# A seven-product scheme for pairs of gate/up units in six of eight feed-forwards

### Which function is being tuned?

```python
def swiglu(x, w13, w2):
    gate, up = jnp.split(x @ w13, 2, axis=-1)
    return (jax.nn.silu(gate) * up) @ w2

x = layer_norm(ALPHA * x + 0.5 * swiglu(x, ffn1_w13[i], ffn1_w2[i]), ln_g[i, 0], ln_b[i, 0])
...
x = layer_norm(ALPHA * x + 0.5 * swiglu(x, ffn2_w13[i], ffn2_w2[i]), ln_g[i, 2], ln_b[i, 2])
```

### What does the change do?

For two neighbouring units and all 256 tokens, the gate/up work is a 2 x 2 by 2 x 2 block product: 8 block products before, 7 in the Winograd form of Strassen's scheme after. Three pairs (units 2 and 3, 5 and 6, 8 and 9) are so treated in six feed-forwards; the first and the last are not. The sums of token blocks are made once in each feed-forward (`row_forms`, `row_lows`), those of weight blocks before each pair (`form_1` to `form_4`, the third in place of a raw block); the outputs are put together from the products by VectorE. The weight ring has six slots in place of five, and DMA scratch is cut to make room.

```diff
-SLOTS = 5
-HELD = 4
+SLOTS = 6
+HELD = SLOTS - 1
+PAIRED = (2, 5, 8)
...
+def ffn_order(pairs):
+    order = [("up", 0, 0), ("up", 0, 1)]
+    for i in range(1, FIT):
+        if i - 1 in pairs:
+            continue
+        if i in pairs:
+            order += [("up", i + 1, 0), ("up", i, 0), ("up", i, 1), ("up", i + 1, 1), ("down", i - 1, 0), ("down", i, 0)]
+        else:
+            order += [("up", i, 0), ("up", i, 1), ("down", i - 1, 0)]
+    return order + [("down", FIT - 1, 0)]
...
-        ahead.append(len(free) - 2)
+        ahead.append(len(free) - 3)
```

ScalarE's list, unit before a pair and the pair:

```diff
                     for i in range(FIT):
...
+                        if i + 1 in pairs:
+                            split_hi(act, A(i + 2))
+                            form_high(pairs.index(i + 1), 2, form_2h, form_2)
...
+                            silu(i, t, ps[:, 4 + t, 0:256])
...
+                        if i + 1 in pairs:
+                            form_high(pairs.index(i + 1), 1, form_1h, form_1)
...
+                        gated_high(i)
+                        if i == 0 and pairs:
+                            act.wait_ge(sem("rows_made"), b("rows_made", 0) + 1)
+                            act.activation(rows_h[:, :, :, :], rows_s[:, :, :, :], ACT.Copy).then_inc(sem("rows_hi"), 1)
```

VectorE's list:

```diff
+                    def row_forms():
+                        first, second_ = xT[:, 0:4, :], xT[:, 4:8, :]
+                        r0, r1 = slice(0, P), slice(P, 2 * P)
+                        ch.link(tt(rows_s[:, 0], first[:, :, r1], second_[:, :, r1], ALU.add))
+                        ch.link(tt(rows_s[:, 2], first[:, :, r0], first[:, :, r1], ALU.subtract))
+                        ch.wait()
+                        ch.step(tt(rows_s[:, 1], rows_s[:, 0], first[:, :, r0], ALU.subtract))
+                        tt(rows_s[:, 3], second_[:, :, r0], rows_s[:, 1], ALU.subtract).then_inc(sem("rows_made"), 1)
+
+                    def row_lows():
+                        dve.wait_ge(sem("rows_hi"), b("rows_hi", 0) + 1)
+                        tt(rows_l[:, :, :, :], rows_s[:, :, :, :], rows_h[:, :, :, :].bitcast(F32), ALU.subtract).then_inc(sem("rows_lo"), 1)
+
+                    def before_pair(q):
+                        n, v, made = pairs.index(q), A(q + 1), b("form_made", 0)
+                        landed(dve, v)
+                        landed(dve, v + 1)
+                        tt(form_1[:, :], raw_of(v + 1), raw_of(v), ALU.subtract).then_inc(sem("form_made"), 1)
+                        split_lo(dve, v)
+                        landed(dve, v + 2)
+                        dve.wait_ge(sem("form_made"), made + 4 * n + 1)
+                        tt(form_2[:, :], raw_of(v + 2), form_1[:, :], ALU.subtract).then_inc(sem("form_made"), 1)
+                        gate_rows(q - 1, 0, ps[:, 4, 256:512])
+                        tt(raw_of(v + 1), raw_of(v + 2), raw_of(v + 1), ALU.subtract).then_inc(sem("form_made"), 1)
+                        gate_rows(q - 1, 1, ps[:, 5, 256:512])
+                        form_low(n, 1, form_2l, form_2, form_2h)
+                        form_low(n, 2, form_1l, form_1, form_1h)
+                        gated_low(q - 1)
...
+                        if i == 1 and pairs:
+                            row_lows()
+                        if i + 1 in pairs:
+                            before_pair(i + 1)
+                            continue
...
+                        if i == 0 and pairs:
+                            row_forms()
```

Within a pair VectorE also makes the fourth weight form, its low part, and five sums of 128 x 512 from the products. TensorE's list for a pair:

```diff
+                        used(product(4, rows_of(0, 0), hi(v), lo(v), True))
+                        product(5, form_of(1), form_2h, form_2l, True).then_inc(sem("form_used"), 1)
+                        product(7, form_of(0), form_1h, form_1l, True).then_inc(sem("form_used"), 1)
+                        used(product(5, form_of(2), hi(v + 1), lo(v + 1), True))
+                        used(product(7, form_of(3), hi(v + 2), lo(v + 2), False))
+                        used(product(4, rows_of(1, 0), hi(v + 3), lo(v + 3), False))
+                        product(5, rows_of(1, 1), form_4h, form_4l, True).then_inc(sem("form_used"), 1)
+                        for j in (q, q + 1):
+                            dn_ready(j - 1)
+                            for t in range(NT):
+                                dn(j - 1, t, 0)
+                            gturn(j)
+                            for t in range(NT):
+                                last = dn(j - 1, t, 1)
+                            used(last)
```

More of the change, by code:

```diff
@@ L105, with pairs_of @@
 }
+def pairs_of(layer, w):
+    return () if (layer, w) in ((0, 0), (DEPTH - 1, 1)) else PAIRED
+def ffn_order(pairs):
[8 more added lines that the diff above has]
+    return order + [("down", FIT - 1, 0)]
 def stages_plan():
@@ L112, in stages_plan @@
         mix = ("dsa", "fox", "mla", "dsa")[layer]
-        plan.append(dict(kind="ffn", w=0, layer=layer, units=3 * FIT))
+        plan.append(dict(kind="ffn", w=0, layer=layer, units=3 * FIT, pairs=pairs_of(layer, 0)))
         plan.append(dict(kind="norm", g=3 * layer, eps=4 * LN_EPS, c=ALPHA))
@@ L126, in stages_plan @@
         plan.append(dict(kind="norm", g=3 * layer + 1, eps=LN_EPS, c=2 * ALPHA))
-        plan.append(dict(kind="ffn", w=1, layer=layer, units=3 * FIT))
+        plan.append(dict(kind="ffn", w=1, layer=layer, units=3 * FIT, pairs=pairs_of(layer, 1)))
         if layer < DEPTH - 1:
@@ L154, in stages_plan @@
             made.update(xt_act=2, xh_half=2, xt_half=2)
+        if st["kind"] == "ffn":
+            n = len(st["pairs"])
+            made.update(h0_done=FIT - 2 * n, rows_made=min(n, 1), rows_hi=min(n, 1), rows_lo=min(n, 1), form_made=4 * n, form_hi=3 * n,
+                        form_lo=3 * n, form_used=3 * n, term_kept=2 * n, term_sum=2 * n, block_made=3 * n)
         if "lift" in st:
@@ L268, in build @@
         sines = nc.alloc_sbuf_tensor_at("sines", [P, 2 * W], F32, offset=weights_at + 4 * HELD * W)
+        xT_at = nc.sbuf_base
         xT = sb("xT", [P, KT, S])
@@ L271, in build @@
         xl = sb("xl", [P, KT, S], F32R)
+        cx_at = nc.sbuf_base
         cx = sb("cx", [P, KT, S])
+        oh_at = nc.sbuf_base
         oh = sb("oh", [P, KT, S], F32R)
+        ol_at = nc.sbuf_base
         ol = sb("ol", [P, KT, S], F32R)
+        xn_at = nc.sbuf_base
         xn = sb("xn", [P, NT, DM])
@@ L277, in build @@
         gt = sb("gt", [P, 2, S])
+        heads_at = nc.sbuf_base
         qk_tm = sb("qk_tm", [P, 2 * NT * 4 * MD])
@@ L314, in build @@
         m8 = sb("m8", [P, 2, 8])
+        bh_at = nc.sbuf_base
         bh = sb("bh", [P, 4, S], F32R)
@@ L325, in build @@
         kr = sb("kr", [P, NT, RP])
+        form_1 = nc.alloc_sbuf_tensor_at("form_1", [P, W], F32, offset=heads_at)
+        form_1l = nc.alloc_sbuf_tensor_at("form_1l", [P, W], F32R, offset=heads_at)
+        form_1h = nc.alloc_sbuf_tensor_at("form_1h", [P, W], F32R, offset=heads_at + 4 * W)
+        form_2 = nc.alloc_sbuf_tensor_at("form_2", [P, W], F32, offset=heads_at + 8 * W)
+        form_4l = nc.alloc_sbuf_tensor_at("form_4l", [P, W], F32R, offset=heads_at + 8 * W)
+        form_2h = nc.alloc_sbuf_tensor_at("form_2h", [P, W], F32R, offset=heads_at + 12 * W)
+        form_2l = nc.alloc_sbuf_tensor_at("form_2l", [P, W], F32R, offset=cx_at)
+        form_4h = nc.alloc_sbuf_tensor_at("form_4h", [P, W], F32R, offset=xT_at)
+        rows_s = nc.alloc_sbuf_tensor_at("rows_s", [P, 4, 4, P], F32, offset=xn_at)
+        rows_l = nc.alloc_sbuf_tensor_at("rows_l", [P, 4, 4, P], F32R, offset=xn_at)
+        rows_h = nc.alloc_sbuf_tensor_at("rows_h", [P, 4, 4, P], F32R, offset=bh_at)
+        term = [nc.alloc_sbuf_tensor_at(f"term{n}", [P, 512], F32, offset=(oh_at, ol_at)[n // 2] + 16 * S + 2048 * (n % 2)) for n in range(4)]
         zf = gt[:, 0, 0:3 * NT * NH].rearrange("p (n t h) -> p n t h", n=3, t=NT)
@@ L533, in sources @@
                 w2 = a["ffn1_w2" if st["w"] == 0 else "ffn2_w2"][L].rearrange(rows, p=P)
[L534 to L538, removed]
+                for what, i, m in ffn_order(st["pairs"]):
+                    if what == "up":
+                        out_.append(w13[:, 4 * m:4 * m + 4, :, 256 * i:256 * i + 256])
+                    else:
+                        out_.append(w2[:, 2 * i:2 * i + 2, :])
             if kind == "index":
@@ L602, in build, with ffn_units, whole, landed @@
                                                                        for u, src in enumerate(units)])
-        def ffn_units(u):
-            return (lambda i: u + max(3 * i - 1, 0)), (lambda i: u + min(3 * i + 4, 3 * FIT - 1))
+        def ffn_units(st):
+            order = ffn_order(st["pairs"])
+            return (lambda i: st["u"] + order.index(("up", i, 0))), (lambda i: st["u"] + order.index(("down", i, 0)))
+        def whole(st, i):
+            return sum(j not in st["pairs"] and j - 1 not in st["pairs"] for j in range(i + 1))
+        def landed(eng, u):
+            eng.wait_ge(sem(f"loaded{slot[u]}"), 16 * nth[u])
```

(167 more changed lines are left out.)

### Where does the old version spend its time?

The page is one execution under the profiler, slowest core; times in us unless marked ns, Lnnn a source line. Parts: engine busy times, 40 slices in busy tenths (PEclk is TensorE's granted clock), DMA queues, the critical chain, the costliest instruction groups (busy, mean ns, idle before and its releaser), DMA issues. The chain is left out here.

```text
span 2507.2 us, 32781 instructions
## 1 busy us (share of the span) xinstructions
PE 2454.2 (98%) x13239; PEld 2066.9 (82%) x13239; DVE 1515.6 (60%) x2174; ACT 1184.2 (47%) x1505; POOL 421.2 (17%) x463
## 2 busy tenths in 40 slices
PE   9999999999999999999989999999999998999999
PEld 7888878888888888888877888888878877898998
DVE  5556674464455744644666456446765667897554
ACT  5444554454454544444455444445554445444442
POOL 0002310000001100000231000002249702680000
PEclk9999999999999999999999999999999999999999
DMA  7655446556554455556425555555445542335553
GB/s 246 192 192 159 135 143 193 185 171 192 191 164 139 136 187 189 178 185 187 147 85 168 185 189 180 185 185 163 145 135 185 186 150 89 114 128 193 178 191 126
DMA packets 313943, 418.09 MB, mean 167 GB/s; under 512 B 18762, under 2 KB 271043, under 8 KB 313795
## 3 DMA queue, kind: packets, MB, share of 16 engines
q1 hardware_dynamic: 313794, 416.01, 51.5%
HBM read 414.92 MB, written 1.05 MB: 166 GB/s over the span
## 5 line engine op out<-in xcount | busy, mean ns | idle before, releaser
L487 DVE TENSOR_TENSOR wlo<-raw,whi 128x2048 fp32r<-128x2048 f32 (+1 forms) x388 | 902.1, 2330 | 590.8 <-ACT whi L479 589.9
L479 ACT ACTIVATE whi<-raw 128x2048 fp32r<-128x2048 f32 (+1 forms) x393 | 741.8, 1893 | 462.5 <-DMA raw<-in_ffn_w_dram 401.1
L634 PE MATMUL ps<-whi,xh 128*128 128x512 f32 (+1 forms) x1799 | 678.8, 377 | 7.5 <-DVE wlo L1524 2.2
L636 PE MATMUL ps<-whi,xl 128*128 128x512 f32 (+1 forms) x1799 | 671.4, 373 | 0.0
L635 PE MATMUL ps<-wlo,xh 128*128 128x512 f32 (+1 forms) x1799 | 671.2, 373 | 0.0
L634 PEld LDWEIGHTS ps<-whi,xh 128*128 128x128 f32 x1799 | 339.0, 188 | 73.2 <-issue 11.6
L636 PEld LDWEIGHTS ps<-whi,xl 128*128 128x128 f32 x1799 | 339.0, 188 | 59.9
L635 PEld LDWEIGHTS ps<-wlo,xh 128*128 128x128 f32 x1799 | 339.3, 189 | 57.7
L634 PE MATMUL ps<-whi,oh 128*128 128x512 f32 x944 | 380.0, 403 | 0.0
L636 PE MATMUL ps<-whi,ol 128*128 128x512 f32 x944 | 369.1, 391 | 0.0
L635 PE MATMUL ps<-wlo,oh 128*128 128x512 f32 x944 | 367.9, 390 | 0.0
(11 more groups left out here) (364 smaller groups left out, 2738.3 us busy)
## 6 DMA issues: line engine op xcount, KB each, us to landing
raw<-in_ffn_w_dram SPq DMA_DIRECT2D x350, 512.0 KB, 4.8
raw<-in_ffn_w_dram SPq DMA_DIRECT2D x88, 1024.0 KB, 4.9
raw<-in_w_ff_dram SPq DMA_DIRECT2D x32, 1024.0 KB, 5.2
raw<-in_w_out_dram SPq DMA_DIRECT2D x20, 1024.0 KB, 4.9
raw<-in_w_in_dram SPq DMA_DIRECT2D x20, 1024.0 KB, 5.2
raw<-in_dsa_w_in_dram SPq DMA_DIRECT2D x32, 512.0 KB, 4.8
raw<-in_dsa_w_in_dram SPq DMA_DIRECT2D x12, 1024.0 KB, 5.1
raw<-in_fox_w_in_dram SPq DMA_DIRECT2D x16, 512.0 KB, 5.0
```

Of the source, the lines that this page charges most:

```text
L479: act.activation(hi(u)[:, 0:w], raw[:, (slot[u] + 1) % SLOTS, 0:w], ACT.Copy).then_inc(sem("hi_ready"), 1)
L487: dve.tensor_tensor(lo(u)[:, 0:w], raw[:, (slot[u] + 1) % SLOTS, 0:w], hi(u)[:, 0:w].bitcast(F32), ALU.subtract).then_inc(sem("lo_ready"), 1)
L634: pe.matmul(o, ah, bh, start=start, stop=False, skip_group_check=True)
L636: return pe.matmul(o, al, bh, start=False, stop=stop, skip_group_check=True)
```

### What were the times without the change?

| what | before |
|---|---|
| median time, 3 runs | 2507.85 us (2507.78 to 2508.29) |
| span of the profiled execution | 2507.2 us |
| TensorE matmul busy | 2454.2 us (98%) |
| VectorE busy | 1515.6 us (60%) |
| ScalarE busy | 1184.2 us (47%) |
| GpSimd busy | 421.2 us (17%) |
| mean granted TensorE clock | 0.996 |
| HBM read | 414.92 MB, 166 GB/s over the span |
| inside a feed-forward, 450 to 500 us: TensorE / VectorE / ScalarE busy | 50.00 / 24.41 / 21.03 us of 50 |

### What was expected?

The prediction took TensorE to bound each feed-forward: the first pair's 7.9 us loss less two gains of 2.2 us gave +3.5 us, +21 us for six. It expected 2529 us, between 2506 and 2548 us.

### What happened to the run time?

New time over old: 1.0118, so slower.

The changed kernel takes 2537.01 us (2536.23 to 2537.53, 4 runs) against 2507.82 us before: ratio 1.0118, interval [1.0106, 1.0130], 29.2 us slower.

A forecast was written before the change was run, and what follows sets the result against it.

The forecast's parts named there:

- TensorE bounds the feed-forward, and a product is worth 2.7 us: Inside a feed-forward TensorE is busy all 50 us; a product of 12 matmuls costs 2.7 us, eighteen dropped save 49 us.
- VectorE's load fits into the time of three units: Over a pair and a plain unit, VectorE's work takes about 44.5 us against 47.8 us of TensorE, fitting barely.
- Second and third pairs gain 2.2 us each, with a gate that is 0.5 us late: At the plain unit after a pair, VectorE's gate comes about 0.5 us late; second and third pairs gain 2.2 us each.
- The first pair has no lead and waits 10.6 us: Before unit 1's gated transposes TensorE waits some 10.6 us for VectorE's list, so the first pair loses 7.9 us net.
- Later products of the first pair find their operands ready: After the first wait, later products of the first pair find their operands ready; no size was given.
- The sixth slot only moves loads that are in time: In the weight ring, the sixth slot only moves loads that land in time already; no size was given.
- The sum: +3.5 us for a paired feed-forward, +21 in all: First pair's +7.9 us less 2 x 2.2 us gives +3.5 us per paired feed-forward, +21 us for six: 2529 us.

### Why the time was as forecast, and what of the forecast was off

The main cause of the loss: in each of the six feed-forwards with pairs, TensorE stands still for 9.6 us before it can transpose the gated rows of unit 1, because VectorE has the row sums, their low parts, two weight forms and a weight low in its list ahead of the first gate, and a third form ahead of the second, with ScalarE's high part of form 2 ahead of the SiLU. Six times 9.6 are 57.7 us, more than the 49 us that 18 dropped products save, and the lower clock behind these waits costs another 11.7 us. With the first pair left out and the other two kept the kernel took 2500.05 us in place of 2537.01; with all pairs kept, and two operations moved, the low parts of the row sums behind the gates on VectorE and the high part of form 2 behind the first SiLU on ScalarE, it took 2500.14.

Point by point:

- *TensorE bounds the feed-forward, and a product is worth 2.7 us.* Right. Four plain products took 10.88 us before the change (456.63 to 467.51), 2.72 each. Four products on row forms took 11.10 us (385.50 to 396.60), 2.78 each, a term of 0.22 us a pair that the forecast did not have. TensorE's busy time fell by 30 us and not by 49: of the 19 us some 12 are matmuls at half the clock, some 4 the slower products on row forms, and some 3 the last matmul ahead of each of 18 waits, which is listed with its full 0.39 us where otherwise the next one starts 0.23 us after it.
- *VectorE's load fits into the time of three units.* Right: 41.3 us busy of 47 between 428 and 475 us. In that stretch TensorE was busy all 47.00 us. The page "VectorE: DVE Perf Modes" of the Trainium skill, in its perf-mode tier table, has a two-source float32 operation of 2048 elements at the slowest mode, 2293 ns; the trace agrees with 2.28 to 2.29 us, for the new forms as for the old lows.
- *Second and third pairs gain 2.2 us each, with a gate that is 0.5 us late.* Right within 0.2 us. The second gained 2.0 us with the late gate behind it. The waits are listed as 0.26 to 0.29 us, but the 12 matmuls and the transposes around such a gate took 3.55 us from start to start (473.18 to 476.73) where they took 3.08 before, so that it costs 0.47. The third pair, with no late gate behind it, gained 2.4.
- *The first pair has no lead and waits 10.6 us.* The mechanism was right, with every operation in the order given; the wait was 9.6. In a run of VectorE's list each large operation starts 2.20 us after the one before it and not 2.29, as the next one begins while the last still ends, so that adding durations overstates a chain. Counted from the transposes of unit 0, the second gate ended 21.1 us later where 21.8 was forecast, and TensorE was through with the first half of the down product 11.5 us later where 11.2 was forecast; the two make up the 1 us. (The terms of that sum add up to 379.8; 379.9 was written.)
- *Later products of the first pair find their operands ready.* Right, no product waits there.
- *The sixth slot only moves loads that are in time.* Right: with six slots and no pairs the kernel took 2506.07 us, interval of the ratio [0.9983, 1.0001].
- *The sum: +3.5 us for a paired feed-forward, +21 in all.* This is where the forecast was too small: 5.35 us on average and 32.1 in all, less some 3 us from elsewhere, 29.2 in the time. The main step that failed is a term that was not there, the clock. The sum took each matmul after the wait at the pace of before, and the first of them ran at 1.2 GHz. With TensorE kept busy through the wait by 40 matmuls that nobody reads, the kernel took 2523.84 us, 13.2 us less than the changed kernel, and 11.7 of these lie in the six feed-forwards. That miss was partly hidden, by luck, by a wait forecast 1 us too long in six places and by the 3 us that the rest of the program gave back.

What a paired feed-forward pays, put together: the long wait costs 9.8 us, as the matmul after 367.99 would have started 0.23 us later, at 368.22, and the transposes started at 378.01; the two late gates cost 2 x 0.47, the clock about 1.95, the products on row forms 3 x 0.22; three dropped products save 3 x 2.72. That is 5.2 us of the measured 5.35.

It was *not* a lack of VectorE's throughput: with the row lows behind the gates and the same amount of work the kernel took 2519.80 us, 17.2 less, and no later product waited in their place.

### What carries over to other kernels?

Where a change takes work from the bounding engine and puts more on helpers, their load over a stage is not the question; find the first place where the bounding engine waits for something small (here a gate of 0.42 us) and count what now stands ahead of it in the helpers' lists, in both of them, since freeing one list shows the next wait in the other. A scheme that pays in the steady state can lose at the entry of each stage: here a later pair gained 2.0 to 2.4 us, and the entry waited 9.6 us. Price a new idle stretch of TensorE at more than its length: here 1.5 to 2.3 us came on top of each 9.6.

### What was not expected of the hardware?

The granted clock was at or near 0.50 (0.50 to 0.55 over the next 2.9 us) behind each of the eighteen waits of 9.6, 7.0 and 4.7 us: six in the changed kernel, six with the row lows moved, six with the SiLU moved too. The slow matmuls went on for 3.4 to 4.8 us from the transposes after a wait of 9.6, for 3.0 to 5.5 us after 7.0, and for 3.0 to 5.1 us after 4.7; those after the wait ended at 378.01 start 0.42 to 0.43 us apart up to 381.05, and 0.23 apart from 381.39 on. With waits of 2.9 us it is not so regular. In the kernel without the first pair, windows behind four of its six waits have:

```profile
370.00:373.00 3.00, 3.00 (x11) 2.53 (x11) 2.57 (x2) 2.03 (x2) 0.00 (x0) 0.56 0.04 8
...
559.00:562.00 3.00, 3.00 (x12) 2.50 (x13) 2.73 (x2) 2.32 (x3) 0.00 (x0) 0.73 0.00 0
...
874.40:878.00 3.60, 3.60 (x11) 3.04 (x12) 2.77 (x3) 2.46 (x3) 0.00 (x0) 0.53 0.01 2
...
1551.40:1555.00 3.60, 3.60 (x18) 3.06 (x19) 3.22 (x3) 2.92 (x3) 0.00 (x0) 1.00 0.00 0
```

In the first three paired feed-forwards the clock fell, and from those transposes to the next ones went 18.2 to 18.5 us; in the last three it did not, and 16.8 to 16.9 us went, with the same instructions and the same wait. The page "TensorE: Matmul & The Clock Gate" of the Trainium skill, in its part 1 on the HAM clock gate, has an idle TensorE put to 1.2 GHz, and says that how many matmuls run slow differs between runs of the same kernel. The traces agree: the clock was low after each of the long waits, and the number of slow matmuls differed even within one execution, from 6 to 9 behind six equal waits of 9.6 us.
